# First layer's set-up, input product, recurrent heads, norm and output product in one program part, on one Trainium2 core

## The edit

The mixer of the first layer, with all set-up, becomes one program part. One list of steps gives the order in which every engine does its share. The input product is cut anew into seven chunks, ordered so that the gate columns and the first heads' q and k come first, then v and o by heads; the 8 gate columns are part of the first chunk. The steps of the heads stand between the quarter pieces of the product's chunks. The decay exponent of a head is summed in PSUM (the causal mask as a bfloat16 matmul) and ScalarE adds the key's column as a bias in the exponential. The weights of the output product come by rows; it starts with the rows of the first two heads, and its two row tiles are finished one after the other. Cut to its core:

```diff
-    for n0 in range(0, 3072, BANK):
-        cols(a["a_w_in"][0], n0, n0 + BANK)
-    cols(a["a_w_in"][0], 3072, 3080)
-    for c in range(2):
-        cols(a["a_w_out"][0], c * BANK, (c + 1) * BANK)
+    w_in = rows_of(a["a_w_in"][0])
+    q, k, v, o, g = [lambda h0, h1, at=at, w=w: (at + h0 * w, at + h1 * w)
+                     for at, w in ((0, 128), (512, 128), (1024, 256), (2048, 256), (3072, 8))]
+    for spans in ([g(0, 1), q(0, 3)], [q(3, 4), k(0, 3)], [k(3, 4), v(0, 1)], [v(1, 3)], [v(3, 4), o(0, 1)], [o(1, 3)],
+                  [o(3, 4)]):
+        for i in range(2):
+            loads.append(Joined([w_in[:, 4 * i:4 * i + 4, n0:n1] for n0, n1 in merged(spans)]))
+    by_rows(a["a_w_out"][0])
     mlp([a["mlp_w_up"][0]], a["mlp_w_down"][0], D_FF, 512)
...
+def mlstm_taken(K, c, t):
+    qk, v, o = K.qk[:, t, :], K.v_ext[:, t, :, 0:M_DV], K.o[:, t, :]
+    return {0: [(o[:, D:D + 8], 0, 8), (qk[:, 0:384], 8, 392)],
+            1: [(qk[:, 384:896], 0, 512)],
+            2: [(qk[:, 896:1024], 0, 128), (v[:, 0, :], 128, 384)],
+            3: [(v[:, 1, :], 0, 256), (v[:, 2, :], 256, 512)],
+            4: [(v[:, 3, :], 0, 256)],
+            5: [], 6: []}[c]
+def mlstm_gated(K, c, t):
+    return {4: [(K.o[:, t, 0:256], 256, 512)], 5: [(K.o[:, t, 256:768], 0, 512)],
+            6: [(K.o[:, t, 768:1024], 0, 256)]}.get(c, [])
...
+def mlstm_mixer(K, a, tail):
...
+    bank = lambda c, t: 2 * ((c + 1) % 2) + t
+    TILE_BANK = [6, 7, 6, 7]
+    Z_BANK = ((4, 5), (6, 7))
...
+    def steps():
+        for j in range(2):
+            yield "high", 0, j
+            yield "low", 0, j
+        for pair in range(4):
+            yield "xturn", pair
+        for n in (1, 2):
+            for j in range(2):
+                yield "high", n, j
+                yield "low", n, j
+        extra = {(1, 0): [("take", 0, 0)], (1, 1): [("take", 0, 1), ("bias",)],
+                 (2, 0): [("gturn",)], (2, 1): [("tiles", 0), ("colturn",)],
+                 (3, 0): [("gscan",), ("take", 1, 0)], (3, 1): [("gcol",), ("take", 1, 1)],
+                 (4, 0): [("angle",), ("tiles", 1)], (4, 1): [("tiles", 2)],
+                 (5, 0): [("scores", 0), ("take", 2, 0)], (5, 1): [("take", 2, 1)],
+                 (6, 0): [("tiles", 3)], (6, 1): [("scores", 1), ("values", 0)],
+                 (7, 0): [("stats", 0), ("take", 3, 0)], (7, 1): [("scores", 2), ("take", 3, 1)],
+                 (8, 0): [("values", 1)], (8, 1): [("scores", 3), ("stats", 1), ("values", 2)],
+                 (9, 0): [("sin",), ("take", 4, 0), ("stats", 2)], (9, 1): [("take", 4, 1)],
+                 (10, 0): [("values", 3)], (10, 1): [("stats", 3), ("norm",)],
+                 (11, 0): [("take", 5, 0), ("norm2",), ("fold", 0), ("fold", 1)],
+                 (11, 1): [("take", 5, 1), ("gated", 0, 0), ("gated", 1, 0),
+                           ("fold", 2), ("fold", 3)],
+                 (12, 1): [("zturn", 0, 0)],
+                 (13, 0): [("zturn", 1, 0), ("low", 15, 0), ("take", 6, 0), ("low", 15, 1)],
+                 (13, 1): [("take", 6, 1), ("gated", 0, 1), ("gated", 1, 1)]}
+        for n in range(14):
+            for t in range(TT):
+                yield "dense", n // 2, n % 2, t, range(4)
+                yield from extra.get((n, t), [])
+            for j in range(2):
+                yield "high", n + 3, j
+                if n != 12:
+                    yield "low", n + 3, j
+        for k in range(2):
+            yield "out", 0, 0, k
+        for k in range(2):
+            yield "out", 0, 1, k
+        yield "zturn", 0, 1
+        yield "zturn", 1, 1
+        for t in range(TT):
+            for k in range(2):
+                yield "out", 1, t, k
+        yield "high", 17, 0
+        yield "high", 17, 1
+        yield "low", 17, 0
+        yield "low", 17, 1
+        yield "last", 0, 0
+        yield "high", 18, 0
+        yield "high", 18, 1
+        yield "last", 0, 1
+        yield "low", 18, 0
+        yield "low", 18, 1
+        yield "given",
+        yield "last", 1, 0
+        yield "last", 1, 1
+    with nc.Block(no_gpsimd_drain=True) as block:
+        @block.sync
+        def _(sp):
+            load_weights(K, sp, 0)
+            sp.dma_start(K.x[:, :, :], a["x"][0].rearrange("(t p) d -> p t d", p=P)).then_inc(K.input_loaded, 16)
+            for n in range(1, SLOTS):
+                load_weights(K, sp, n)
...
+            refill(K, sp, first - AHEAD, 1)
...
+            refill(K, sp, first - AHEAD + 1, 2)
+            load_rows(K, sp, {0: a["mix_ln_g"][0], 1: a["mix_ln_b"][0]})
+            refill(K, sp, first - AHEAD + 3, 11)
+            sp.wait_ge(K.scores_ready.sem, H)
+            load_rows(K, sp, {2: a["mlp_ln_g"][0], 3: a["mlp_ln_b"][0]})
+            given.sp(sp)
+            refill(K, sp, first - AHEAD + 14, 6)
+        @block.tensor
+        def _(pe):
+            for step, *args in steps():
+                if step == "dense":
+                    c, half, t, ks = args
+                    n = first + 2 * c + half
+                    width = mlstm_width(c)
+                    weights_here(K, pe, n)
+                    if half == 0 and ks[0] == 0 and c >= 2:
+                        if mlstm_gated(K, c - 2, t):
+                            pe.wait_ge(K.o_ready.sem, gated_before(c - 2, t))
+                        if mlstm_taken(K, c - 2, t):
+                            pe.wait_ge((K.act_took if t == 0 else K.dve_took).sem, c - 1)
+                    w = [joined(part[:, n % PARTS, :], 4, width) for part in (K.wh, K.wl)]
+                    for k in ks:
+                        kk = 4 * half + k
+                        if c == 0 and t == 0 and k % 2 == 0:
+                            pe.wait_ge(K.input_low.sem, kk // 2 + 1)
+                        mm = product(K, K.psum[:, bank(c, t), 0:width], stationary(K.xT)(kk, t),
+                                     [part[:, k, :] for part in w], kk == 0, kk == KT - 1)
+                    if k == 3 and t == 1:
+                        mm.then_inc(K.load_used, 1)
+                    elif k == 3 and half == 1:
+                        mm.then_inc(K.filled.sem, 1)
+                elif step == "xturn":
+                    pair, = args
+                    if pair == 0:
+                        pe.wait_ge(K.input_loaded, 16)
+                        pe.wait_ge(K.masked, 1)
+                    for j in range(2):
+                        for t in range(TT):
+                            kk = 2 * pair + j
+                            tr = nc.tensor.transpose(K.psum[:, 4 + pair, (2 * j + t) * P:(2 * j + t + 1) * P],
+                                                     K.x[:, t, kk * P:(kk + 1) * P], K.ident[:, :])
+                    tr.then_inc(K.input_turned.sem, 1)
+                elif step == "gturn":
+                    pe.wait_ge(K.act_took.sem, 1)
+                    pe.wait_ge(K.dve_took.sem, 1)
+                    for i in range(2):
+                        for t in range(TT):
+                            tr = nc.tensor.transpose(K.psum[0:H, 4, (i * TT + t) * P:(i * TT + t + 1) * P],
+                                                     K.o[:, t, D + i * H:D + (i + 1) * H], K.ident[:, :])
+                    tr.then_inc(K.gates_turned.sem, 1)
+                elif step == "colturn":
+                    pe.wait_ge(K.small_loaded, 16 * K.small_loads)
+                    nc.tensor.transpose(K.psum[:, 5, 0:K.n_cols], K.z[0:K.n_cols, 0, 0:P],
+                                        K.ident[0:K.n_cols, 0:K.n_cols]).then_inc(K.cols_turned.sem, 1)
...
+                elif step == "scores":
+                    h, = args
+                    if h == 0:
+                        pe.wait_ge(K.masks_ready.sem, 1)
+                        pe.wait_ge(K.masked, 2)
+                        pe.wait_ge(K.gates_v.sem, 4)
+                        pe.wait_ge(K.gates_a.sem, 4)
+                        pe.wait_ge(K.tile_act.sem, 2)
+                    else:
+                        pe.wait_ge(K.weights_ready.sem, h)
+                    if h == 2:
+                        pe.wait_ge(K.tile_dve.sem, 2)
+                    for s, q0, q1, at in pieces:
+                        nc.tensor.matmul(K.psum[:, 5, at:at + q1 - q0], K.qkT[:, H + h, s * P:(s + 1) * P],
+                                         K.qkT[:, h, q0:q1], start=True, stop=True)
+                        nc.tensor.matmul(K.psum[:, 4, at:at + q1 - q0], K.sel[0:H, h, :], K.gates[0:H, 2, q0:q1],
+                                         start=True, stop=False)
+                        mm = nc.tensor.matmul(K.psum[:, 4, at:at + P], K.lower16[:, :], K.ident16[:, :], start=False,
+                                              stop=True)
+                    mm.then_inc(K.scores_ready.sem, 1)
+                elif step == "values":
+                    h, = args
+                    pe.wait_ge(K.weights_ready.sem, h + 1)
+                    if h == 0:
+                        pe.wait_ge(K.tile_dve.sem, 2)
```

(144 more changed lines are left out.)

463 lines of the change are left out of this document (273 added, 190 removed).

## The computation

```python
def mlstm_mixer(x, w_in, b_ig, b_fg, head_g, w_out):      # x (1, 256, 1024), w_in (1024, 3080)
    proj = x @ w_in
    q, k, v, o, ig, fg = jnp.split(proj, M_SPLITS, axis=-1)   # 4 heads: q, k 128 wide, v, o 256 wide
    q = q.reshape(B, S, M_HEADS, M_DK).astype(jnp.float32) * (M_DK ** -0.5)
    ...
    log_i = soft_cap(ig.astype(jnp.float32) + b_ig)           # 15 * tanh(. / 15)
    log_f = jax.nn.log_sigmoid(soft_cap(fg.astype(jnp.float32) + b_fg))
    h = mlstm_chunkwise(q, k, v, log_i, log_f)
    mu = jnp.mean(h, axis=-1, keepdims=True)
    var = jnp.mean(jnp.square(h - mu), axis=-1, keepdims=True)
    h = (h - mu) * lax.rsqrt(var + LN_EPS) * head_g.reshape(M_HEADS, M_DV)
    return (jax.nn.sigmoid(o) * h.reshape(B, S, D_MODEL)) @ w_out

# inside mlstm_chunkwise, for each head:
    b = jnp.cumsum(lfc, axis=-1)
    log_d = b[..., :, None] - b[..., None, :] + igc[..., None, :]
    log_d = jnp.where(causal, log_d, -jnp.inf)
    m_t = jnp.maximum(jnp.max(log_d, axis=-1), log_inter)
    d = jnp.exp(log_d - m_t[..., None])
    s = jnp.einsum('bhtk,bhsk->bhts', qc, kc) * d
    num = jnp.einsum('bhts,bhsv->bhtv', s, vc) + ...
    den = jnp.sum(s, axis=-1) + ...
    h = num / jnp.maximum(jnp.abs(den), jnp.exp(-m_t))[..., None]
```

## Baseline

| what | us |
|---|---|
| median of two runs | 1358.19 (1356.02 to 1360.37) |
| the profiled execution, its own time | 1361.94 |
| span of the profiled execution | 1359.6 |
| TensorE matmul busy | 1248.2 (92%) |
| TensorE weight load busy | 1014.5 (75%) |
| VectorE busy | 762.1 (56%) |
| ScalarE busy | 615.1 (45%) |
| GpSimd busy | 45.5 (3%) |
| mean granted TensorE clock | 0.959 |

### One profiled run, no edit

How to read it: one execution, slowest core, us unless ns; L and a number is a source line. 1 busy time by engine, 2 the same in 40 slices (tenths; PEclk the granted TensorE clock), 3 DMA queues, 4 the chain that set the end, 5 groups by cost and what they waited for, 6 DMA issues and landing times. The chain is left out here.

```text
span 1359.6 us, 15232 instructions
## 1 busy us (share of the span) xinstructions
PE 1248.2 (92%) x5941; PEld 1014.5 (75%) x5941; DVE 762.1 (56%) x983; ACT 615.1 (45%) x865; POOL 45.5 (3%) x63
## 2 busy tenths in 40 slices
PE   4987789999988888999998999997989998999997
PEld 4874568888767676888876888886767777888875
DVE  5533575454767657545477544444866545555555
ACT  3442344444443534444445544444676555444444
POOL 1000000000000000000001000000101100000000
PEclk9985899999999798999999999998999999999999
DMA  8540345555456034555543555552542315555540
GB/s 286 170 171 0 125 147 186 186 186 186 157 180 213 16 116 155 186 186 185 186 155 124 200 191 189 190 189 81 177 155 94 101 32 170 186 186 186 186 155 31
DMA packets 118070, 210.71 MB, mean 155 GB/s; under 512 B 8096, under 2 KB 59120, under 8 KB 118000
## 3 DMA queue, kind: packets, MB, share of 16 engines
q1 hardware_dynamic: 118000, 209.75, 45.6%
HBM read 208.68 MB, written 1.05 MB: 154 GB/s over the span
## 5 line engine op out<-in xcount | busy, mean ns | idle before, releaser
L235 DVE TENSOR_TENSOR wl<-ring,wh 128x2048 fp32r<-128x2048 f32 (+1 forms) x173 | 394.1, 2280 | 345.8 <-ACT wh L227 345.7
L227 ACT ACTIVATE wh<-ring 128x2048 fp32r<-128x2048 f32 (+1 forms) x173 | 329.4, 1905 | 320.7 <-PE psum L285 296.5
L283 PE MATMUL psum<-wh,xT_high 128*128 128x512 f32 (+2 forms) x1056 | 422.5, 400 | 30.5 <-DVE xT_low L850 11.4
L285 PE MATMUL psum<-wh,xT_low 128*128 128x512 f32 (+2 forms) x1056 | 414.0, 392 | 0.0
L284 PE MATMUL psum<-wl,xT_high 128*128 128x512 f32 (+2 forms) x1056 | 413.2, 391 | 0.0
L283 PEld LDWEIGHTS psum<-wh,xT_high 128*128 128x128 f32 x1056 | 201.8, 191 | 76.5 <-issue 19.7
L285 PEld LDWEIGHTS psum<-wh,xT_low 128*128 128x128 f32 x1056 | 201.8, 191 | 42.5
L284 PEld LDWEIGHTS psum<-wl,xT_high 128*128 128x128 f32 x1056 | 202.2, 191 | 38.3
L283 PE MATMUL psum<-wh,hidT_high 128*128 128x512 f32 (+2 forms) x472 | 178.5, 380 | 6.6 <-DVE hidT_low L748 6.6
L284 PE MATMUL psum<-wl,hidT_high 128*128 128x512 f32 (+2 forms) x472 | 178.0, 379 | 0.0
L285 PE MATMUL psum<-wh,hidT_low 128*128 128x512 f32 (+2 forms) x472 | 178.0, 379 | 0.0
(11 more groups left out here) (284 smaller groups left out, 958.3 us busy)
## 6 DMA issues: line engine op xcount, KB each, us to landing
ring<-in_mlp_w_up SPq DMA_DIRECT2D x32, 1024.0 KB, 5.2
ring<-in_mlp_w_down SPq DMA_DIRECT2D x32, 1024.0 KB, 4.9
ring<-in_ffn_wg SPq DMA_DIRECT2D x44, 512.0 KB, 3.7
ring<-in_ffn_wu SPq DMA_DIRECT2D x44, 512.0 KB, 4.7
ring<-in_ffn_wd SPq DMA_DIRECT2D x22, 1024.0 KB, 5.0
ring<-in_a_w_in SPq DMA_DIRECT2D x12, 1024.0 KB, 6.4
ring<-in_ple_w_gate SPq DMA_DIRECT2D x12, 1024.0 KB, 5.0
ring<-in_w_in SPq DMA_DIRECT2D x10, 1024.0 KB, 5.1
```

Source lines behind the costliest of these rows:

```text
L227: K.nc.scalar.activation(K.wh[:, n % PARTS, 0:w], K.ring[:, n % SLOTS, 0:w], ACT.Copy).then_inc(K.high_ready, 1)
L235: K.nc.vector.tensor_tensor(K.wl[:, n % PARTS, 0:w], K.ring[:, n % SLOTS, 0:w], K.wh[:, n % PARTS, 0:w].bitcast(F32), ALU.subtract).then_i ...
L283: nc.tensor.matmul(out, x[0], w[0], start=start, stop=False)
L285: return nc.tensor.matmul(out, x[1], w[0], start=False, stop=stop)
```

## A guess before measuring

TensorE was taken to bound the dense products, short waiting chains the work between. 12.6 + 87.4 + 20.4 + 6 = 126.4 us replaces 172.6, 46 us less, plus some 3 us from the row tile: 1309 us, range 1296 to 1328.

## Measured

Faster: a run takes 2.7% less time than it did.

The changed kernel takes 1327.61 us (median of 11 runs, 1315.71 to 1329.11), the kernel before 1360.65 us (10 runs, 1356.02 to 1370.47). The ratio is 0.9733, with a 95% interval of 0.97 to 0.9766: the medians lie 33 us apart, and the interval stands for 32 to 41 us.

The account below looks back on a forecast made before the run.

Parts of the forecast that it names:

- TensorE bounds the dense products, and the head work goes under them: First layer's mixer: TensorE limits input and output products, 87.4 us; everything between moves under this dense stream, ending at 126.4 us.
- 6 us of stalls: Mixer's dense stream: allowance for places where a step of the heads is not ready when TensorE comes to it.
- The conversion of slow work to full clock: Small work between the products: busy 8.34, 24.60, 3.67 us at clocks 0.62, 0.53, 0.59 becomes 20.4 us at full clock.
- VectorE does not become the limit: Mixer: VectorE's 34.1 us in the input product plus some 24 us moved in make about 58 of 86 us.
- The early start: Mixer's start: set-up no longer holds back the transposes of x, so the dense stream is estimated from 12.6 us.
- 3 us more from finishing one row tile of the output product early: End of output product: one row tile finished early lets its layer norm run under the other, some 3 us gained.
- All later stages at nothing: Stages behind the mixer: the forecast sum gave them no term, neither gain nor loss.
- The strongest way to the other side: Mixer: late head steps hold up dense products; 2 us per each of 28 quarter pieces, clock falling too: about 1362 us.

## Looking back

### Why the prediction came out as it did

The outcome is 33 us faster. Its main cause is that the gates, heads and norm of the first layer now run between the pieces of the dense products: with these steps alone put back behind the input product the kernel took 1363.9 us against 1327.7, and they took 52.3 us by themselves, with TensorE's clock at 0.55.

The forecast was 1309 us, within 1296 to 1328. The measured 1327.6 lies 0.4 us inside the edge, and two thirds of the forecast gain of 49 us arrived. The mechanism in the changed stage was right; that the total stayed inside the range is owed to its width.

- **TensorE bounds the dense products, and the head work goes under them: right.** The sum had 87.4 us of dense work, 20.4 us of head work at full clock and 6 us of stalls, from 12.6 us on, so an end at 126.4 us in place of 172.6. The first dense matmul started at 12.4 us, and the last one of the output product ended at about 122.0 us (start 121.61, 0.39 long). That is 109.6 us, so the stalls were about 2 us and not 6, if the other terms are taken as they stand. TensorE's named waits in that stretch add up to 1.4 us.
- **The conversion of slow work to full clock: right as far as the total shows.** Busy time times granted clock (8.34, 24.60 and 3.67 us at 0.62, 0.53 and 0.59) gave 20.4 us. With the 87.4 us of dense work this is 107.8 us, and the stretch took 109.6. The head work by itself cannot be told apart there. The 8.34 us also hold the last 2.6 us of the 8-column product, which ended at 93.8 us in the kernel before and not at 91.2, so the term was somewhat too high.
- **VectorE does not become the limit: right.** It was busy 73.2 of 110.8 us. The forecast had 58 of 86 us, the same two thirds.
- **The early start: right.** The sum let the dense stream begin some 8 us earlier, at 12.6 us in place of 20.8, and it began at 12.4. With TensorE held back until all small transfers had landed, 14 us later, the kernel took 13.6 us more (12.6 by the traces), so the start counts nearly in full.
- **3 us more from finishing one row tile of the output product early: wrong, nothing was gained there.** The step took this overlap to be new, and the kernel before had it already. There VectorE begins the first tile's sum and norm at 167.41 us, 5 us before the last matmul of the output product, which starts at 172.43; in the changed kernel it begins at 117.41 us, 4 us before the last one, at 121.61. From the end of the output product to the feed-forward's next weights it took 17.2 us (122.0 to 139.24) in place of 14.7 (172.6 to 187.31). The changed kernel's timeline, VectorE and TensorE between the two row tiles' norms, then the kernel before:

```profile
126.39 2.29 DVE L242 TENSOR_TENSOR wl<-ring,wh 128x2048 fp32r<-128x2048 f32 x1 [0.66 <-ACT wh L234]
128.60 1.28 DVE L829 BATCH_NORM_STATS2 bn<-z 128x6 f32<-128x512 f32 x2
...
131.67 1.41 DVE L846 SCALAR_TENSOR_TENSOR x<-z,rstd,rows 128x512 f32<-128x512 f32 x2
132.48 1.97 PE L924 MATMUL psum<-ident,x 128*128 128x128 f32 x8 [3.68 <-DVE x L846]
...
134.67 0.63 PE L291 MATMUL psum<-wl,xT_high 128*128 128x512 f32 x1
```

```profile
167.41 1.28 DVE L803 SCALAR_TENSOR_TENSOR z<-x,psum 128x512 f32<-128x512 f32 x2 [1.14 <-PE psum L285]
...
176.68 2.28 DVE L235 TENSOR_TENSOR wl<-ring,wh 128x2048 fp32r<-128x2048 f32 x1
...
182.75 1.32 PE L917 MATMUL psum<-ident,x 128*128 128x128 f32 x8 [1.31 <-DVE x L839]
```

  In both kernels VectorE splits a weight load (2.29 and 2.28 us) before it takes the second tile's statistics, and the second tile is ready for TensorE about 10 us after the product's end. What differs is the clock: the kernel before is at half from 177 to 181 us and at full behind the second tile, the changed kernel is at half from 131 to 138 us, so its matmuls for the second tile start at 0.63 us each, 0.39 before. From that tile's first matmul to the feed-forward's next weights it took 5.1 us against 3.5, and its transposes ahead of it 1.6 against 1.1, which makes most of the 2.5 us. This is read from the traces; no run changed this order alone.
- **All later stages at nothing: wrong, and this is the step that failed.** The sum has no term for them. At the feed-forward the gain stood at 48.1 us against 49 forecast, and part of that agreement is luck: the stage up to the end of the output product gave 50.6 us against 46, and the row tiles gave 2.5 us less in place of 3 more. Of the 48.1 us, 3.1 went between there and the second layer's attention, where the changed kernel had 6.6 us at half clock and the kernel before full clock for the same matmuls, and 12.4 us in that attention, which took 67.19 us in place of 54.81 with 54.6 us at half clock in one piece. No instruction of it differs. With four extra matmuls ahead of each unit's scores it took 55.14 us at a clock of 0.97, and the kernel 1318.7 us in place of 1327.7. With the same matmuls in both kernels the change gave 43.7 us, against 37.5 without them on that chip and 33.0 in the first comparison. So the shortfall against 49 fell from 11.5 or 16 us to 5.3: the larger part of it is this clock.
- **The strongest way to the other side**, head steps that come late and hold up the products behind them, did not occur: the longest such wait was 0.8 us.

By the mean clocks of the stage, 0.55 in 67.19 us and 0.81 in 54.81 us, the changed kernel had 60.5 us at half clock in the attention and the kernel before 20.8, and the stage took 12.4 us longer. The Trainium skill, "TensorE: Matmul & The Clock Gate", section "Terms", puts the cost of half clock at the time spent in it times one half, so an estimate by that page is 20 us. The measurement decides: the page's product is an upper bound here, for at full clock the stage is held back by ScalarE and VectorE as well (TensorE is busy 46.4 of the 54.8 us in the kernel before).

TensorE is idle for 4.02 us ahead of the turning that opens the stage, in both kernels, and in both the clock then goes to half, for 6.65 us in the changed kernel and for 3.3 us in the kernel before. It returns to full for some 3.5 us and falls again, at 404.1 and at 447.0 us, though no wait of TensorE between was longer than 0.88 us. The changed kernel's short piece, then the second piece in the kernel before, which took 54.6 us in the changed one:

```profile
393.85:400.50 6.65, 5.36 (x24) 4.99 (x24) 2.92 (x8) 2.31 (x6) 0.00 (x0) 0.50 0.01 4
```

```profile
447.00:460.70 13.70, 13.08 (x52) 8.88 (x53) 7.80 (x21) 7.46 (x31) 0.00 (x0) 0.50 0.05 16
```

The Trainium skill, in the same page's section "HAM oscillation — how this bites in real kernels", says that idle gaps of the array bring the clock down. The traces agree as to the first piece, behind 4.02 us of idle time, and not as to the second, which has no such gap ahead of it.

What stays open is why the changed kernel is held at half clock so long. All three traces of it, one shifted by 13 us as a whole, have the same 54.6 us, and the clock rises only 3.7 us into the dense product behind the stage (455.02 to 458.7). The two traces of the kernel before have 13.7 us in this second piece, and 20 and 24 us in the stage; the one with the head steps put back has 13.7 us and later 17.0. So the time since launch alone does not decide it. With the extra matmuls the second piece does not come at all, in either kernel.

### What to carry to other kernels

A chain of short steps that stands alone costs twice here, by its waits and by the clock that is at half in it. As its price inside a dense stream, busy time times the granted clock at which it was measured held here: the sum came within 2 us in 110.

When idle time is taken out of one stage, read the granted clock of the later stages before the gain is booked: here a third of it was lost again in code that nobody had touched. Where two kernels differ by such a stretch, the same filler in both gives a better size of the change itself.

Before a forecast books an overlap, look in the trace of the kernel before whether it is there already: here the 3 us for it were counted although the kernel before had the same overlap.

### What the runs showed of the hardware

- A stage can keep half clock although TensorE's records leave hardly a gap: 54.6 us at 0.50 with matmuls busy 51.5 us, mostly with products of 64 to 256 float32 columns. Four float32r matmuls of 256 columns in each of 16 units brought 0.97.
- The clock did not follow from the waits just ahead: behind waits of 1.67 and 1.43 us it was at half for 6.6 us in one kernel, and behind waits of 1.67 and 1.44 us at full in the other, for the same matmuls.
- The same 64-column float32 matmul has 409 ns in its records at half clock and 272 at full, so less than twice; the ends of these records are modelled. 96 of them kept TensorE busy for 22.5 and 13.0 us.
- The mean clock of a run orders its time: the changed kernel took 1315.7 to 1319.4 us at 0.967 to 0.970, and 1325.3 to 1329.1 at 0.956 to 0.958.
